# Split products of a hybrid decoder trunk: loop order of three passes and three column groups

### What is the reference?

```python
y = jnp.concatenate([att, glr.astype(att.dtype)], axis=-1) @ w_out
...
def swiglu(h, w_up, w_down):
    gate, up = jnp.split(h @ w_up, 2, axis=-1)
    return (jax.nn.silu(gate) * up) @ w_down
...
        x = x + y
        x = x + swiglu(rmsnorm(x, W['ffn_norm'][i]), W['w_up'][i], W['w_down'][i])
        gate = jax.nn.sigmoid(rmsnorm(x, W['ple_norm'][i]) @ W['w_ple_gate'][i])
        x = x + (p[i] @ W['w_ple'][i]) * gate
```

### Which lines change?

The loop over the three column groups moves from the callers into `three_pass`, inside the loop over the passes. For one weight tile the order was group 0: three passes, group 1: three passes, group 2: three passes; it becomes pass 0: three groups, pass 1: three groups, pass 2: three groups. Each group still writes its own bank, with the same passes in the same order. All six callers change in the same way; the core of the diff:

```diff
-def three_pass(pe, out, w, x, g, first, last):
+def three_pass(pe, ps, bank, w, x, first, last):
 
     for i, (a, b) in enumerate(((0, 0), (0, 1), (1, 0))):
-        m = pe.matmul(out, w[a], x[b][:, g * GC:(g + 1) * GC], start=first and i == 0, stop=last and i == 2)
+        for g in range(G):
+            m = pe.matmul(ps[:, bank + g, 0:GC], w[a], x[b][:, g * GC:(g + 1) * GC], start=first and i == 0, stop=last and i == 2)
     return m
...
         def up_products(slot, i):
             for d in range(KD):
-                for g in range(G):
-                    m = three_pass(pe, ps[:, 3 * i + g, 0:GC], w_at(slot, d * 2 * P + i * P), h_at(d), g, d == 0, d == KD - 1)
+                m = three_pass(pe, ps, 3 * i, w_at(slot, d * 2 * P + i * P), h_at(d), d == 0, d == KD - 1)
             return m
```

More of the change, by code:

```diff
@@ L2194, in _ @@
                     pe.wait_ge(mix_odd if d % 2 else mix_even, d // 2 + 1)
-                for g in range(G):
-                    m = three_pass(pe, ps[:, 4 * s + g, 0:GC], weights.parts(s, d), [mix[:, a, d, :] for a in range(2)], g,
-                                   d == 0, d == KD - 1)
+                m = three_pass(pe, ps, 4 * s, weights.parts(s, d), [mix[:, a, d, :] for a in range(2)], d == 0, d == KD - 1)
                 if d == KD - 1:
@@ L2365, in down_product @@
             for i in range(2):
-                for g in range(G):
-                    m = three_pass(pe, ps[:, 3 * (d % 2) + g, 0:GC], w_at(slot, i * D + d * P),
-                                   [hidden[:, parity, i, a, :] for a in range(2)], g, i == 0, i == 1)
+                m = three_pass(pe, ps, 3 * (d % 2), w_at(slot, i * D + d * P), [hidden[:, parity, i, a, :] for a in range(2)],
+                               i == 0, i == 1)
             m.then_inc(down_done, 1)
@@ L2382, in ple_gate @@
                 pe.wait_ge(h_ready, KD + d + 1)
-                for g in range(G):
-                    m = three_pass(pe, ps[:, b + g, 0:GC], w_at((BLOCKS + n) % 2, d * P), h_at(d), g, d == 0, d == KD - 1)
+                m = three_pass(pe, ps, b, w_at((BLOCKS + n) % 2, d * P), h_at(d), d == 0, d == KD - 1)
             return m
@@ L2388, in embed @@
             for i in range(KP):
-                for g in range(G):
-                    m = three_pass(pe, ps[:, b + g, 0:GC], w_at((BLOCKS + n) % 2, (KD + i) * P),
-                                   [hidden[:, 1, i, a, :] for a in range(2)], g, i == 0, i == KP - 1)
+                m = three_pass(pe, ps, b, w_at((BLOCKS + n) % 2, (KD + i) * P), [hidden[:, 1, i, a, :] for a in range(2)],
+                               i == 0, i == KP - 1)
             m.then_inc(ple_done, 1)
@@ L2402, in _ @@
             for i in range(2):
-                for g in range(G):
-                    m = three_pass(pe, ps[:, 3 * i + g, 0:GC], w_at(0, d * 2 * P + i * P), h_at(d), g, d == 0, d == KD - 1)
+                m = three_pass(pe, ps, 3 * i, w_at(0, d * 2 * P + i * P), h_at(d), d == 0, d == KD - 1)
         m.then_inc(gate_done, 2)
```

### What did one profiled run look like?

The page is one execution under the profiler, slowest core; times in us unless marked ns, Lnnn a source line. Parts: engine busy times, 40 slices in busy tenths (PEclk is TensorE's granted clock), DMA queues, the critical chain, the costliest instruction groups (busy, mean ns, idle before and its releaser), DMA issues. The chain is left out here.

```text
span 3214.9 us, 41921 instructions
## 1 busy us (share of the span) xinstructions
PE 2944.9 (92%) x17340; PEld 2519.7 (78%) x17340; DVE 1730.0 (54%) x2107; ACT 790.2 (25%) x1124; POOL 476.5 (15%) x486
## 2 busy tenths in 40 slices
PE   7999999898788788999999999882799999999998
PEld 6754444563566488999999999881699999999988
DVE  4699969965666544343333434638533343433553
ACT  3213431350455223111111111410311111111222
POOL 3242345646432030000000000000000000000000
PEclk9999999999899889999999999996899999999999
DMA  6501110657210231111111110110111111111011
GB/s 202 157 14 55 55 42 21 186 166 234 79 50 27 59 117 46 53 40 53 40 53 40 40 53 24 49 41 29 45 44 50 40 53 40 47 46 53 17 50 69
DMA packets 157723, 207.42 MB, mean 65 GB/s; under 512 B 14582, under 2 KB 118686, under 8 KB 157517
## 3 DMA queue, kind: packets, MB, share of 16 engines
q1 hardware_dynamic: 142549, 154.17, 15.0%
q0 software_dynamic: 14976, 50.35, 5.2%
HBM read 182.00 MB, written 22.71 MB: 64 GB/s over the span
## 5 line engine op out<-in xcount | busy, mean ns | idle before, releaser
L2103 PE MATMUL ps<-h_split,w_split 128*128 128x352 f32 x7488 | 1217.2, 324 | 17.7 <-DVE w_split L2573 8.2
L2103 PEld LDWEIGHTS ps<-h_split,w_split 128*128 128x128 f32 x7488 | 1207.8, 189 | 24.6 <-issue 12.4
L2103 PE MATMUL ps<-hidden,w_split 128*128 128x352 f32 x3456 | 566.3, 323 | 0.0
L2103 PEld LDWEIGHTS ps<-hidden,w_split 128*128 128x128 f32 x3456 | 558.1, 188 | 0.0
L2611 DVE TENSOR_TENSOR xT<-xT,ps 128x1056 f32<-128x1056 f32 x176 | 220.5, 1253 | 203.1 <-PE ps L2103 202.9
L374 PE MATMUL ps<-w_chunk,hT 128*128 128x512 f32 (+1 forms) x720 | 318.4, 596 | 0.0
L374 PEld LDWEIGHTS ps<-w_chunk,hT 128*128 128x128 f32 (+1 forms) x720 | 126.9, 181 | 171.3 <-issue 166.8
L2590 DVE TENSOR_TENSOR hT<-hT,ps 128x1056 f32<-128x1056 f32 x44 | 55.0, 1254 | 362.0 <-PE ps L2103 362.0
L2464 ACT CAST w_split<-hT 128x2048 fp32r<-128x2048 f32 (+1 forms) x82 | 145.3, 1772 | 388.2 <-PE ps L2103 388.2
L2573 DVE TENSOR_TENSOR w_split<-hT,w_split 128x2048 fp32r<-128x2048 f32 (+1 forms) x82 | 175.0, 2134 | 80.5 <-ACT w_split L2464 79.3
L2600 DVE TENSOR_TENSOR hT<-hT,ps 128x1056 f32<-128x1056 f32 x44 | 55.2, 1254 | 234.0 <-PE ps L2103 234.0
(11 more groups left out here) (356 smaller groups left out, 3246.5 us busy)
## 6 DMA issues: line engine op xcount, KB each, us to landing
hT<-in_w_up SPq DMA_DIRECT2D x44, 1024.0 KB, 5.2
hT<-in_w_down SPq DMA_DIRECT2D x22, 1024.0 KB, 4.9
w_chunk<-in_w_in SPq DMA_DIRECT2D x5, 2048.0 KB, 8.7
hT<-in_w_ple_gate SPq DMA_DIRECT2D x16, 512.0 KB, 3.9
xT<-in_x_prompt SPq DMA_DIRECT2D x8, 512.0 KB, 4.7
w_gate_tile<-in_w_in SPq DMA_DIRECT2D x8, 512.0 KB, 5.2
w_out_raw<-in_w_out SPq DMA_DIRECT2D x8, 512.0 KB, 4.3
x_rows<-in_x_prompt SPq DMA_DIRECT2D x16, 256.0 KB, 2.7
```

The costliest lines, as they stand in the source:

```text
L2103: m = pe.matmul(out, w[a], x[b][:, g * GC:(g + 1) * GC], start=first and i == 0, stop=last and i == 2)
```

### What were the times without the change?

| | before |
|---|---|
| time, median of 3 (lowest to highest) | 3216.59 us (3215.59 to 3218.46) |
| span of the profiled execution | 3214.9 us |
| TensorE matmul busy | 2944.9 us, 92% |
| TensorE weight loads busy | 2519.7 us, 78% |
| VectorE busy | 1730.0 us, 54% |
| ScalarE busy | 790.2 us, 25% |
| mean granted TensorE clock | 0.961 |
| matmuls of `three_pass` | 7488 + 3456 + 576 |

### What did the forecast say?

The prediction took TensorE to bound the stretches touched, through the 160 ns pace of 11,520 split products. With 0 ns saved on each, the time stayed at 3,216 us, range 3,205 to 3,222.

### Faster or slower?

About level: a run takes 0.36% more time than it did.

| | before | after |
|---|---|---|
| time, median of 5 (lowest to highest) | 3216.59 us (3215.59 to 3218.46) | 3228.93 us (3228.48 to 3231.09) |
| ratio to before | 1 | 1.0036, interval 1.0023 to 1.0048 |
| span of the profiled execution | 3214.9 us | 3229.3 us |
| mean granted TensorE clock | 0.961 | 0.961 |

A forecast was written before the change was run, and what follows sets the result against it.

The forecast's parts named there:

- TensorE bounds these stretches: Full slices of the two feed-forward stages: TensorE busy 100.00 of 100 us, VectorE 34 to 41, ScalarE 16 to 17.
- no product, load or wait is added: Split products: the change removes no product or weight load; evictions wait for all three banks before and after; no wait moves.
- the order of the banks costs or saves nothing: All 11,520 split products: the 13.3 ns beyond the columns belong to the handover between short products and stay; 0 ns saved.
- an order over banks would remove the excess: Split products: if all 13.3 ns came from repeating one bank, up to 153 us would go, 3,063 us; faster by over 0.2%: 0.14.
- Sum: 11,520 x 0 ns: All split products, 7,488 + 3,456 + 576: the change was to save 0 ns on each, leaving 3,216 us.
- The f32 products of other stages: Eight into one bank: 429 ns a record, 2 ns over columns; nine round three banks: 296 ns, 2.6 over; order changes nothing.
- Slower by over 0.2%: Whole kernel: the outcome of a time more than 0.2% above the one before, given a chance of 0.07.
- one mean of 160 ns: Split products: 39 in 6.40 us, so 38 steps in 6.08 us, 160 ns each, against 146.7 ns for 352 columns.
- The named way to slower: Split products: 40 ns per bank change, now paid by every third; 7,680 more pay it, 307 us, 3,524 us; slower: 0.07.

### Why was the prediction wrong?

The main cause: the change reorders not only the PSUM banks but also the addresses at which the moving tiles begin, and the pace of these fp32r products follows that order. Groups 0 and 2 of 352 columns begin at one remainder modulo 256 bytes, A, and group 1 at the other, B. On the 7,488 products that read `h`, the activations of the gate, up and gated-embedding products, the nine products of a weight tile began at AAA BBB AAA (or, at every other depth step, with A and B exchanged) and now begin at ABA ABA ABA; the mean distance of successive starts rose from 160.13 to 161.70 ns. On the 576 of the output projection, which read `mix`, it rose from 162.05 to 163.72. On the 3,456 that read `hidden`, the input of the down products and the embedding, which got the same reordering but whose sequence of addresses modulo 256 bytes is the same in both orders, it went from 161.65 to 161.53. That is 11.8 + 1.0 - 0.4 = 12.4 us, against the 12.3 us by which the kernel became slower. Shown by runs: with the old order kept and only the low half of `h` moved by 128 bytes, the kernel took 3226.67 us against 3218.20; with the new order and the same move, which gives the same sequence, 3227.34; with a third order that changes banks at 7 of 9 steps but keeps the old sequence of remainders, 3219.41.

- That TensorE bounds these stretches, at full clock and without gaps: right. Two stretches of 100 us still show TensorE busy for 100.00 us at a granted clock of 1.00, and an added nanosecond per product appears in the time.
- That no product, load or wait is added: right as far as it went. The count of matmuls and weight loads is the same, 17,340 each, and 12.4 us lie in the distances between products that wait for nothing; the idle time ahead of the products of `h` moved only from 17.7 to 19.6 us.
- That the order of the banks costs or saves nothing: right for the pace of products that follow one another without a wait. With the same sequence of addresses the old and the new loop order both had a mean of 161.23 ns. The view that an order over banks would remove the excess of some 13 ns per product over its 352 columns, worth 153 us, was rightly held unlikely: the lowest pace of any run of 72 or more products was 158.3 ns.
- The step that failed is the conclusion from it: "Sum: 11,520 x 0 ns". It took the bank for the only thing that a product's place in the order touches. The change also moves the start of the moving tile, and this is worth +1.6 ns on 8,064 of the 11,520 products. The f32 products of other stages, which stood as evidence that order is free, last 296 and 429 ns a record and were compared by a mean of a run, with 2 to 3 ns over their columns; they could not show what a product of 160 ns with an fp32r tile does. Slower by over 0.2% had been given a chance of 0.07.
- What could have been seen before: the pace of these products was not one number. In the kernel before, 72 products took 11.62 us in the gated embedding, 159.2 ns each, and 144 products from `hidden` 23.41 us, 161.5 ns each, though kind, size and engine are the same. A difference of 2.3 ns among like products says that something other than bank order and length sets part of the pace; the prediction used one mean of 160 ns for all.
- The named way to slower, 40 ns at each change of bank and 3,524 us, had the sign right and the mechanism wrong.

The Trainium skill, TensorE: Matmul & The Clock Gate, section Back-to-back issue gap, gives for an isolated matmul a gap of N/2.4 + 2.5 ns, by which an estimate for 352 columns is 149 ns. The measured distances of 155 to 168 ns lie above it, so for these pairs of load and product the measurement decides; the f32 records of the input projections agree with it if their two passes of 512 columns count as one stream: an estimate of 429 ns by that formula, and 429 measured.

The Trainium skill, Perfetto Trace Analysis, section Matmuls, advises to rotate independent groups through different banks so that evacuation overlaps the next group's matmuls. That is another matter than the pace between products: here evacuation waited for all three banks in either order, and no run shows a gain from rotating inside a group.

Open stays the mechanism inside the chip: the runs show that the sequence of remainders changes the pace with nothing else changed, not what in TensorE or the memory makes it so, nor whether 256 bytes is the exact period, since all starts here were multiples of 128 bytes apart. Open is also why one sequence has more than one steady pace. In the kernel before, the ten runs of 288 products that follow on without a wait all went at 161.1 ns; of the eight with the same sequence that begin after a wait, two went at 161.1, three at 160.0 and three at 158.9. After the change none of the 18 went below 161.7. So part of the 12 us is that the new sequence never settled into a faster pace, and what a run after a wait settles into was not traced to a cause.

### What carries over to other kernels?

A reordering of matmuls can change three orders at once, that of output banks, of weights and of moving addresses; list all three, and ask of each whether like products in the same trace already run at different paces under it. Where TensorE is full of products like these, the places of the moving tiles modulo 256 bytes are worth a trial; here 128 bytes in the place of one buffer were worth 8.5 us of 3218, over two thirds of what the change cost. More products in a row at one remainder did not buy more: with 36 in a row in the gate and up products the kernel took 3217.70 us, and with three in a row and the old order 3218.20. Products of one kernel that got the same edit and did not react are the cheapest control there is: compare them before any experiment.

### What was not expected of the hardware?

The distance between successive fp32r products of 352 columns is not constant but mostly a fixed pattern of 155 to 168 ns that repeats to a nanosecond with the sequence of start addresses, every 4, 9 or 18 products; with the remainder held constant it was a flat 160 ns in one half of a sorted tile. For one and the same sequence a run that begins after a wait settles into one of several such patterns and mostly keeps it: with the low part of `h` shifted by 128 bytes in the old order, runs of 288 took 46.72 us in one place and 45.87 in another. The shorter one in the timeline of that kernel:

```profile
1585.32 45.87 PE L2103 MATMUL ps<-h_split,w_split 128*128 128x352 f32 x288 [1.29 <-DVE xT L2612]
```

So 0.85 us in 46 can differ between two runs of the same sequence; all runs of the shorter kind began after a wait.
